# The norms' inverse roots as exp(-0.5 ln) on ScalarE, with table sets loaded by hand

## What was changed

Each root becomes two activations on ScalarE, Ln with the scale and the epsilon and then Exp with a factor of -0.5, and the reciprocals on VectorE go. The table sets are loaded by hand at the points where the function changes. The filler matmuls ahead of four norms are cut by 17.

```diff
+LN_EXP = "natural_log_exp"
...
-                busy(P1[:, 1, 0:T], 10)
+                busy(P1[:, 1, 0:T], 5)
                 C.take("rms_std")
...
                     linear_squared("gout", KD, both(MIX), n)
-                    busy(P1[:, 1, 0:T], 10)
+                    busy(P1[:, 1, 0:T], 6)
                     C.take("rms_std")
...
-                    busy(P1[:, 1, 0:T], 7)
+                    busy(P1[:, 1, 0:T], 4)
                     C.take("rms_std")
...
-            def root(ap):
-
-                A.take("inverse_var")
-                A.link(a.activation(ap, ap, ACT.Sqrt), "inverse_std")
-
-            def warm(function):
-
-                A.link(a.activation(stat[:, 24:25], c_("ones", 1), function))
+            def table(name):
+
+                a.preload_act_table_set(f"{name}_and_others")
+
+            def inverse_root(dst, src, eps, scale=1.0):
+
+                A.link(a.activation(dst, src, ACT.Ln, bias=eps, scale=scale))
+                return a.activation(dst, dst, ACT.Exp, scale=-0.5)
...
-                warm(ACT.Sqrt)
+                table(LN_EXP)
                 A.take("ln_var")
-                a.activation(rstd[:, 0:T], P1[:, 1, 0:T], ACT.Sqrt, bias=ln_eps, scale=1.0 / D).then_inc(sem("ln_std"), 1)
+                inverse_root(rstd[:, 0:T], P1[:, 1, 0:T], ln_eps, 1.0 / D).then_inc(sem("ln_std"), 1)
...
             def root_of_squares(n):
 
-                warm(ACT.Sqrt)
+                table(LN_EXP)
                 A.take("rms_sum")
-                a.activation(rstd[:, 0:n], P1[:, 0, 0:n], ACT.Sqrt, bias=rms_eps, scale=1.0 / D).then_inc(sem("rms_std"), 1)
+                inverse_root(rstd[:, 0:n], P1[:, 0, 0:n], rms_eps, 1.0 / D).then_inc(sem("rms_std"), 1)
...
             for l in range(2):
+                table(LN_EXP)
                 base = TILE[f"in{l}"]
...
-                warm(ACT.Sqrt)
+                table(LN_EXP)
                 A.take("ss_sum")
-                a.activation(ss[:, 0:12], ss[:, 0:12], ACT.Sqrt, bias=rms_eps, scale=1.0 / HD).then_inc(sem("ss_std"), 1)
-                warm(ACT.Exp)
+                inverse_root(ss[:, 0:12], ss[:, 0:12], rms_eps, 1.0 / HD).then_inc(sem("ss_std"), 1)
                 attention(FOX_PAIRS, lambda u, w: SC[:, u % 4, 0:w], foxP, foxPT)
...
                         if 1 <= m <= 12:
-                            root(rstd[:, :])
+                            A.take("head_sum")
+                            inverse_root(rstd[:, :], P1[:, (m - 1) % 2, :], rms_eps, 1.0 / HD).then_inc(sem("head_std"), 1)
...
                     shifts(2, 24)
+                    table("silu")
                     up_sums()
...
-            def inv_sqrt(dst, src, scale, eps):
-
-                L(v.tensor_scalar(dst, src, scale, eps, ALU.mult, ALU.add))
-                L(v.reciprocal(dst, dst), "inverse_var")
-                V.take("inverse_std")
...
                 V.take("ln_std")
-                L(v.reciprocal(rstd[:, 0:T], rstd[:, 0:T]))
...
-            def inverse(n):
-
-                V.take("rms_std")
-                L(v.reciprocal(rstd[:, 0:n], rstd[:, 0:n]))
...
-                inverse(2 * T)
+                V.take("rms_std")
                 scaled(2, 0)
...
-                        V.take("head_sum")
-                        inv_sqrt(rstd[:, :], P1[:, m % 2, :], 1.0 / HD, RMS_EPS)
+                        V.take("head_std")
```

More of the change, by code:

```diff
@@ L1367, in squares @@
                     a.activation(dst, src, ACT.Square).then_inc(sem("sq"), 1)
-                warm(ACT.Sqrt)
-                A.take("rms_sum")
-                n = segs * T
-                a.activation(rstd[:, 0:n], P1[:, 0, 0:n], ACT.Sqrt, bias=rms_eps, scale=1.0 / D).then_inc(sem("rms_std"), 1)
+                root_of_squares(segs * T)
             def copy_sum(name, p, j, n, to):
@@ L1523, in _ @@
                 side_in(10)
+                table(LN_EXP)
                 A.take("ss_sum")
-                a.activation(ss, ss, ACT.Sqrt, bias=rms_eps).then_inc(sem("ss_std"), 1)
+                inverse_root(ss, ss, rms_eps).then_inc(sem("ss_std"), 1)
+                table("sigmoid")
                 read_tok(2, 0)
@@ L1557, in _ @@
                 A.take("ln_var")
-                a.activation(rstd[:, 0:T], P1[:, 3, 0:T], ACT.Sqrt, bias=ln_eps, scale=0.5 / P).then_inc(sem("ln_std"), 1)
+                inverse_root(rstd[:, 0:T], P1[:, 3, 0:T], ln_eps, 0.5 / P).then_inc(sem("ln_std"), 1)
+                table("silu")
                 for n in range(4):
@@ L1711, in _ @@
                     A.take("lora_sum")
-                    a.activation(rstd[:, 0:T], P1[:, 0, 0:T], ACT.Sqrt, bias=rms_eps, scale=1.0 / (3 * P))\
+                    inverse_root(rstd[:, 0:T], P1[:, 0, 0:T], rms_eps, 1.0 / (3 * P))\
                         .then_inc(sem("lora_std"), 1)
@@ L1720, in _ @@
                     A.take("lora_sum")
-                    a.activation(rstd[:, :], P1[:, 1, :], ACT.Sqrt, bias=rms_eps, scale=1.0 / (2 * P))\
+                    inverse_root(rstd[:, :], P1[:, 1, :], rms_eps, 1.0 / (2 * P))\
                         .then_inc(sem("lora_std"), 1)
@@ L1991, in _ @@
                 V.take("ss_std")
-                L(v.reciprocal(ss, ss))
                 L(v.tensor_tensor(kn, tokg[:, 12:24], gb(ss[:, 12:24], HD), ALU.mult))
@@ L2081, in _ @@
                 V.take("ss_std")
-                L(v.reciprocal(ss[:, 0:12], ss[:, 0:12]))
                 L(v.tensor_tensor(O1, O1, gb(ss[:, 0:12], HD), ALU.mult), "delta_out")
@@ L2339, in up_rows @@
                     mixed_weights(up, 0, j, WS_UP)
-                inverse(n)
+                V.take("rms_std")
                 scaled(segs, 24)
@@ L2490, in _ @@
                     gain("n2g1", 32)
-                    inverse(T)
+                    V.take("rms_std")
                     scaled(1, 24)
```

## What the kernel has to compute

```python
def layer_norm(x, g, b):
    xf = x.astype(jnp.float32)
    mu = xf.mean(-1, keepdims=True)
    var = jnp.square(xf - mu).mean(-1, keepdims=True)
    return ((xf - mu) * lax.rsqrt(var + LN_EPS) * g + b).astype(x.dtype)

def rms_norm(x, g):
    xf = x.astype(jnp.float32)
    y = xf * lax.rsqrt(jnp.mean(xf * xf, axis=-1, keepdims=True) + EPS)
    return (y * g.astype(jnp.float32)).astype(x.dtype)

def l2_normalize(x):
    return x * lax.rsqrt(jnp.sum(jnp.square(x), -1, keepdims=True) + NORM_EPS)

def norm_modulate(h, g, shift, scale):
    return rms_norm(h, g) * (1 + scale) + shift

# hybrid mixer: layer_norm(u, ...) of the convolution, l2_normalize of q and k, rms_norm of the delta rule's output
# after each mixer, feed-forward and expert stage of block 1: layer_norm
# block 2: norm_modulate ahead of each mixer and feed-forward, rms_norm of q and k of each head in layer 0,
#          of the low-rank q and kv rows in layer 1, and of the final rows
```

## Baseline

| | before |
|---|---|
| median of 3 runs | 3052.88 us |
| lowest and highest run | 3044.29, 3058.63 us |
| span of the profiled execution | 3044.2 us |
| TensorE matmul busy | 2802.9 us (92%) |
| VectorE busy | 1851.7 us (61%) |
| ScalarE busy | 1211.4 us (40%) |
| chain that ended last, by engine | PE 58%, DMA 21%, DVE 10%, ACT 7%, issue 3% |

### Profiler output for the unedited kernel

How to read it: one execution, slowest core, us unless ns; L and a number is a source line. 1 busy time by engine, 2 the same in 40 slices (tenths; PEclk the granted TensorE clock), 3 DMA queues, 4 the chain that set the end, 5 groups by cost and what they waited for, 6 DMA issues and landing times.

```text
span 3044.2 us, 73452 instructions
## 1 busy us (share of the span) xinstructions
PE 2802.9 (92%) x28282; PEld 2022.9 (66%) x28282; DVE 1851.7 (61%) x5407; ACT 1211.4 (40%) x3309; POOL 0.2 (0%) x4
## 2 busy tenths in 40 slices
PE   9979999989998889888989889988999999899998
PEld 7858997867555545554555556444588888657887
DVE  5646756564567676766676674775577643554444
ACT  3132212222566666666666662254222311243211
POOL 0000000000000000000000000000000000000000
PEclk9989999999999999999999999999999999999999
DMA  5444434363799999999999991100122213212432
GB/s 218 173 167 168 170 134 166 139 250 121 240 341 331 340 338 333 344 344 337 343 341 346 339 322 61 69 29 15 69 84 84 97 51 116 74 38 70 152 138 84
DMA packets 205884, 576.41 MB, mean 189 GB/s; under 512 B 6496, under 2 KB 6624, under 8 KB 179040
## 3 DMA queue, kind: packets, MB, share of 16 engines
q1 hardware_dynamic: 205536, 571.72, 53.9%
HBM read 570.65 MB, written 1.05 MB: 188 GB/s over the span
## 4 chain that ended last, share of the span: by engine, by line
PE 58%; DMA 21%; DVE 10%; ACT 7%; issue 3%; ACTq 1%; SPq 1%; DVEq 0%
PE P L676 21%; PE P L568 20%; DMA ring<-ws_moe 19%; PE P L1125 5%; ACT arena L1654 3%; ACT ring L1654 2%; PE P L776 1%; PE P L618 1%; DMA arena<-ws_moe 1%; PE P L856 1%; PE P L786 1%; DVE small L1818 1%; DVE arena L1860 1%; DVE arena L2261 1%; PE P L795 1%
## 5 line engine op out<-in xcount | busy, mean ns | idle before, releaser
L1125 PE MATMUL P<-arena 128*32 128x256 f32 x6496 | 372.3, 380 | 20.4 <-DMA arena<-ws_moe 19.4
L1125 PEld LDWEIGHTS P<-arena 128*32 128x32 f32 x6496 | 208.4, 110 | 166.7 <-DMA arena<-ws_moe 28.5
L1125 PE MATMUL P<-ring,arena 128*32 128x256 f32 x4256 | 260.9, 392 | 51.7 <-DMA ring<-ws_moe 50.9
L568 PE MATMUL P<-arena,ring 128*128 128x256 f32 (+1 forms) x1024 | 286.3, 438 | 8.2 <-ACT arena L1445 7.8
L568 PEld LDWEIGHTS P<-arena,ring 128*128 128x128 f32 x1024 | 192.9, 190 | 93.5 <-issue 60.8
L2261 DVE COPY arena<-arena 128x256 f32 x1008 | 209.9, 284 | 71.0 <-DMA arena<-ws_moe 62.2
L1654 ACT ACTIVATE arena<-arena 128x256 f32 x672 | 213.7, 402 | 96.3 <-DMA arena<-ws_moe 89.6
L1654 ACT ACTIVATE arena<-ring 128x256 f32 x672 | 213.7, 403 | 76.2 <-DMA ring<-ws_moe 65.6
L1125 PEld LDWEIGHTS P<-ring,arena 128*32 128x32 f32 x4256 | 140.0, 113 | 156.4 <-DMA ring<-ws_moe 62.5
L2261 DVE COPY arena<-ring 128x256 f32 x1008 | 210.3, 284 | 37.8 <-DMA ring<-ws_moe 29.2
L1125 PE MATMUL P<-arena,MIX 128*32 128x256 f32 x3360 | 195.8, 384 | 13.6 <-DMA arena<-ws_moe 13.5
(11 more groups left out here) (432 smaller groups left out, 3900.8 us busy)
## 6 DMA issues: line engine op xcount, KB each, us to landing
ring<-ws_moe SPq DMA_DIRECT2D x84, 2048.0 KB, 13.7
arena<-ws_moe SPq DMA_DIRECT2D x84, 2048.0 KB, 15.2
ring<-ws_b SPq DMA_DIRECT2D x137, 1024.0 KB, 4.8
ring<-ws_a SPq DMA_DIRECT2D x67, 1024.0 KB, 4.9
cst_sb<-cst SPq DMA_DIRECT2D x1, 1664.0 KB, 9.8
X_sb<-xT SPq DMA_DIRECT2D x1, 1024.0 KB, 4.8
X_sb<-ctxT SPq DMA_DIRECT2D x1, 1024.0 KB, 4.9
out<-Y SPq DMA_DIRECT2D x2, 512.0 KB, 2.6
```

Of the source, the lines that this page charges most:

```text
L568: ins = nc.tensor.matmul(bank(i, n), blockap(s, b % SLOT), rhs(kk), start=kk == 0, stop=kk == k - 1)
L1125: ins = nc.tensor.matmul(acc(g // 2)[BR * j:BR * (j + 1), g % 2], x[:, b * BR:(b + 1) * BR], weights_of(b), start=k == 0, stop=last and kk ...
```

## Expected

At the norms a TensorE-ScalarE-VectorE-TensorE chain was taken to bound the kernel, elsewhere TensorE or expert weights. Savings of 10.6, 7.5 and 3.8 us sum to 22 us, giving 3030 us, between 3018 and 3042 us.

## Measured

The edit saved 0.67% of the run time.

| | before | after |
|---|---|---|
| median (6 runs each) | 3054.57 us | 3032.77 us |
| lowest and highest run | 3044.29, 3063.55 us | 3028.06, 3044.50 us |
| span of the profiled execution | 3044.2 us | 3031.0 us |
| VectorE busy | 1851.7 us | 1772.6 us |
| ScalarE busy | 1211.4 us | 1213.1 us |

The ratio is 0.9933, with a 95% interval from 0.9918 to 0.9948: 0.7% faster, 21.8 us by the medians. The two profiled executions are only 13.2 us apart: the span of the kernel before, 3044.2 us, is that of its fastest runs, 10 us under its median, and that of the kernel after lies near its median.

A forecast was written before the change was run, and what follows sets the result against it.

The forecast's parts named there:

- The sum: Whole kernel: savings at the norms and from table loads add to 22 us, giving 3030 us.
- main term: Norms on the chain: Exp replaces reciprocals; four norms save 2.65 us each, 10.6 us, six save 1.25 us each, 7.5 us.
- The head norms: Grouped-query heads: twelve reciprocals, 40 us of VectorE time, save nothing beside TensorE's back-to-back projection; extra ScalarE passes cost nothing.
- The filler's term: Ahead of norms: the 17 dropped filler matmuls fill waits and end before the scaled rows come, so save nothing.
- The way in which the prediction could fail: After shorter filler: clock halves over five 17 us stretches, losing 85 us against 22 us, near 3116 us; slower 0.04.
- the table loads: Two attention stages and ahead of the routing: Ln and Exp in one set remove 1.28 us loads, 3.8 us.
- The layer norms: Four layer norms: each saves 1.25 us, part of 7.5 us with two narrow root-mean-square norms.

## Looking back

### Why the prediction was right, and which steps of it were not

**The sum and its main term held.** The forecast was 22 us less, 3030 us; measured were 21.8 us less, 3032.77 us. The main cause of the gain is that VectorE's reciprocals are off the chain of waits at the norms, where one of 512 columns took 3.35 us and one of 256 took 1.75 us, and an Exp of 0.63 or 0.42 us took their place. With the reciprocals alone put back at the layer, residual and low-rank norms the ratio to the kernel before went from 0.9933 to 1.0041; with the filler of before as well, to 1.0017. From there to the kernel after it is 26 us by the ratios, with about 7 us of uncertainty, against the 24 us that the rows gave for four reciprocals of 512 and six of 256 columns with their hops. With the longer filler in both kernels, so that they differ in the reciprocals alone, it is (1.0017 - 0.9926) x 3040 = 28 us.

**The head norms were rightly left out.** It was said that 40 us of reciprocals in the grouped-query layer save nothing, since TensorE runs the projection back to back. With these twelve put back the ratio was 0.9935 against 0.9933, and TensorE was busy for all 65 us of a 65 us stretch both ways. VectorE's busy time fell by 79 us in all; what counted was where a TensorE wait hung on it.

**The filler's term held.** It was said that the 17 dropped matmuls fill waits and cost nothing. With them put back into the kernel after, the ratio was 0.9926: right. With the reciprocals back, the kernel with the shorter filler was about 7 us slower than the one with the longer (the intervals allow 1 to 14 us), and its profiled execution had a mean clock of 0.972 and not 0.977. That the filler did this through the clock is not shown: the stretches around the norms differ by 0.3 us in all between these two traces. The way in which the prediction could fail, a clock that falls over long stretches, did not come: 0.978 before and 0.979 after.

**The step that failed is the table loads.** Two attentions and the router were to save 1.28 us each, 3.8 us, though the rows of the chain showed such a load at one attention alone. Only this first attention saved it. There the load ran at 2004.30 us, behind the wait for the first row maximum (the `ACTq` line, on ScalarE's sequencer), and the Exp behind the load (chain of the kernel before):

```profile
2004.25 0.02 ACTq L394
...
2005.59 1.03 ACT arena L1315 x4
```

TensorE's next matmuls in the kernel before, in the kernel after, and with a load put back behind that wait, with their idle time in brackets:

```profile
2006.67 2.08 PE L776 MATMUL P<-arena 64*128 64x512 f32 x4 [2.54 <-ACT arena L1315]
```

```profile
1998.45 1.13 PE L778 MATMUL P<-arena 64*128 64x512 f32 x4 [1.26 <-ACT arena L1317]
```

```profile
1995.02 1.41 PE L778 MATMUL P<-arena 64*128 64x512 f32 x4 [2.54 <-ACT arena L1319]
```

The wait is 1.28 us shorter without the load, and as long as before with it. At the second attention the load had been hidden all along. ScalarE's timeline of the kernel before (start, us, engine, line):

```profile
2699.11 1.28 ACT L1315 ACT_TABLE_LOAD   x1
2702.88 0.69 ACT L1315 ACTIVATE arena<-P,small 128x512 f32<-128x512 f32 x1 [2.48 <-DVE small L1818]
```

The load was over 2.48 us before its Exp, while VectorE still worked toward the row maxima, and taking it away moved nothing there. The code and the traces show what sets the two apart. The load stands directly in front of the Exp. At the second attention the Exp has one wait, for the row maximum, and holds it itself, so the load comes ahead of it. At the first there are two, for the copy of the values and for the row maximum, and the second is an instruction of its own in front of the load.

At the router the stretch became no shorter either: 0.0 to -1.3 us in the six traces without the load. The -1.3 us is the clock: the router's 32 matmuls took 5.20 us in the kernel after, at a granted clock of 0.72, and 3.87 us in the kernel before, at 1.00.

A load that did matter was one that the prediction had no term for: that of Ln at the gates of layer 1, at 497.31 us in the chain before. The stretch from the second layer norm's sum past the gates lasted 31.89 us before and 28.67 us after. Of these 3.2 us, 1.0 came ahead of the gates' 20 matmuls, from the norm; 1.2 in these matmuls, 3.27 us in place of 4.47 us at a granted clock of 0.70 in place of 0.50; and 1.0 behind them, where the load was. With one load put back there the part behind them was 1.3 us longer than in the kernel after. So the term came out as 1.3 + 1.0 = 2.3 us in place of 3.8 us, and from other places than forecast.

That the two passes need no load between them shows at 2577 us in the kernel after, where Exp follows Ln within 0.02 us. The Trainium skill says that one set holds both functions ("ScalarE: Activation LUTs", section "Table sets: the hidden batching unit"), and the trace agrees. Of the price, the Trainium skill gives about 1283 ns for a load, which every load here shows, and a drain of about 1380 ns on top ("ScalarE: Activation LUTs", section "What ACT_TABLE_LOAD costs"). Here the drain does not appear: at the first attention of the kernel before, the load that starts at 2004.30 us takes 1.28 us and the Exp starts at 2005.59 us, and without the load TensorE's wait was shorter by 1.28 us, not by 2.7 us; the measurement decides.

**The layer norms were not alike.** Four were to save 1.25 us each. Behind the first the projection began 0.6 us sooner; with a granted clock of 0.79 in place of 0.62 in the eight us from there the stretch gave 2.0 us. The second gave 1.0 us, and the third nothing, as 78 other matmuls run beside it. The last, with the residual norm behind it, gave 5.9 us where the rows have 1.25 + 2.65 = 3.9 us. The rest is the clock: TensorE's wait ahead of the squares shrank from 1.93 to 0.53 us, and the same 16 matmuls took 7.11 us in place of 8.80 us; the granted clock was 0.95 from 1859 to 1892 us before and 1.00 from 1858 to 1883 us after. In the timelines of the kernel before and of the kernel after:

```profile
1870.72 8.80 PE L646 MATMUL P<-arena,cst_sb 128*128 128x512 f32 x16 [1.93 <-ACT arena L1367]
```

```profile
1868.27 7.11 PE L648 MATMUL P<-arena,cst_sb 128*128 128x512 f32 x16 [0.53 <-ACT arena L1369]
```

These errors nearly cancel, so that the sum came out within 1 us is in part luck; the clock, which had no term, gave 1 to 2 us at some norms and took 1.3 us at the router. What stays open is how much of the 7 us between the two filler lengths is chance, and what made the clock fall later at the gates: it fell there before the load ran.

### What to carry to other kernels

Price a slow VectorE instruction where a TensorE wait ends on it, not by its busy time: here some 25 us of reciprocals on the chain were worth all of the gain and 40 us beside a full projection nothing. One Exp more on ScalarE was cheaper than a reciprocal at the 256 and 512 columns measured here, with Ln and Exp in one table set. Look for each table load in the chain before giving it a price, and look whether it stands ahead of its activation's wait or behind it. A filler that costs nothing beside a short wait should be measured again when the wait changes.

### What the runs showed of the hardware that was not expected

- A table load of 1.28 us in front of a waiting activation can run before that activation's wait is over: at 2699.11 us for an Exp that started at 2702.88 us. At another attention of the same code, where a wait stood as an instruction of its own in front of the load, it ran after that wait, at 2004.30 us.
- A shorter wait can pay twice where the clock stays up behind it: with 0.53 us of idle time in place of 1.93 us, 16 matmuls of 512 columns took 7.11 us in place of 8.80 us.
- The expert stage, which streams its weights and is the same code in all these kernels, varied by 10 us from run to run, half of what the change gained.
